# A decoder layer on eight cores: the recurrence's norm made in another phase, store waits on another engine, and six GpSimd operations in another place

## The chip, the cores and the metric

The kernel runs as one program on all 8 cores of one Trainium2 chip. The time is device microseconds (us) of the slowest core; three runs of the kernel before are shown, and one execution of it was profiled.

Engines as the profile names them: PE (matrix products), DVE (VectorE), ACT (ScalarE), POOL (GpSimd), SP (the engine that here issues every DMA transfer). Each engine works off its own instructions in order and waits on semaphores.

## The reference

One layer of a decoder with three groups of heads side by side, for a prompt of 4096 tokens and 8 samples of 8 tokens. What is computed, cut to what matters here:

```
z = rms_norm(x, norm_g) @ w_in
xa, ga, u, gb, q, k, v, gc = split(z)
xc, conv_new = causal_conv(xa, conv_buf, conv_w, conv_b)
ha, h_last   = rg_lru(xc, h0, ...)                 # recurrence over time
ya = ha * silu(ga)
yb, s_re, s_im = s5_ssm(u, s0_re, s0_im, ...)      # complex diagonal state space model
yb = gelu(yb); yb = yb * sigmoid(yb @ glu_w + glu_b) * silu(gb)
q, k = rms_norm per head; yc = three dilated window attentions, combined, * silu(gc)
y = concat(rms_norm(ya, og_a), rms_norm(yb, og_b), rms_norm(yc, og_c))
x = x + y @ w_out
rms_norm(x, g) = x * rsqrt(mean(x * x) + eps) * g
```

Outputs are x and the new states (convolution inputs, recurrence state, state space state, K and V rows). The rms_norm of ya, the recurrence's output, is what this change moves.

## The kernel before, in words

Each core owns 512 prompt tokens and one sample of 8 tokens. The program has five phases, each a block of instruction streams for the five engines; between two phases every engine waits at a barrier, and semaphores are cleared there.

1. **Projection** (`project`, to about 613 us). The tokens are worked off in blocks of 256 (`TB`). Blocks 0 to 15 and the sample block (`SAMPLE`) make xa, u, k and v and run convolution and recurrence; blocks `OWN0`, `OWN0 + 1` and `OWN_S` (the core's own 512 tokens and the 8 sample tokens) make ga, gb, q and gc. Products are split into high and low parts, three matmuls each (L767 to L769). In the own blocks `silu` (ACT) and `gate` (DVE) form ya = ha * silu(ga) in place in `gate_in`; `y_squares` (ACT), `sum_squares` (PE, L802), `y_root` (ACT, L958) and `finish` (DVE, reciprocal L1204 and product L1207) make its norm and write `yaT`. The channels lie in three groups of 128, so `LT` is 3. `yaT` lies over `xa`, whose last columns are stored as the output conv_p, so `finish` waits for that store (`state_out`). At the end the last 8 tokens' q is normed (`qk_mean` L1153, `qk_root` L920, `qk_norm` L1161) and turned by PE (L793), z is gated (`z_sigmoid` L946, `gate_z` L1189), and SP issues the loads of the attention (`first_loads`, then `store_z`, the store of lru_s, then `far_loads`) and waits until all stores have landed (L723).
2. **Attention** (`attend`, about 616 to 715 us). Twelve tiles (u = 0 to 11, three levels of four). A visit of tile u: PE scores it (L1541 or L1533), DVE adds the bias (L1616), ACT takes exponentials (L1644); two visits later PE turns its weights (L1552) and multiplies with v (L1575). Tiles 0 to 3 read K from `kT` directly. For tiles 4 to 11 POOL gathers K into `k_tiles` (L1510, L1508), two buffers, so the gather of tile u waits for the scores of tile u - 2. Before the first gather POOL waits for `far_loads`. After the gathers of tiles 4 and 5 it runs `into_state`: six tensor operations on 128 x 2048 (L1490 to L1495) that make the table `wv` for the state space phase, with `part` in the second half of `cache`, and only then the gather of tile 6.
3. **State space** (`ssm`, about 716 to 818 us). PE turns tables, ACT copies them, DVE runs `history`; at the end `into_state` and `within` (L1882) and `out` (L1891) on PE, `through` on DVE, and four Gelu activations on ACT (L1971).
4. **Gate of the state space part** (`ssm_gate`), 818 to 840 us.
5. **Output product** (`project_out`), from 840 us; it reads `yaT` and `ybT`.

## Time and profile before

| what | value |
|---|---|
| runs of the kernel before | 915.27, 918.89, 921.25 us; median 918.89 |
| the profiled execution's own time | 917.12 us |
| its span (slowest core, core 2) | 914.3 us |
| spans of the eight cores | 904.5 to 914.3 us |
| busy share of the span | PE 87%, PEld 71%, DVE 60%, ACT 49%, POOL 30% |
| mean granted clock of PE, cores | 0.924 (core 2) to 0.938 |
| DMA | 102.49 MB, mean 112 GB/s |

How to read it: the span goes from the first to the last instruction of one core, and the program's own time is some 3 us more. A busy share is a mean over phases that have different limits; the waits inside each phase tell what a change there is worth. PEclk is the share of full speed granted to PE.

### The profile page before, as it was taken

The numbers are of one execution on the slowest core, as the hardware profiler recorded it, in microseconds if no ns is written. First come the engines' busy times: TensorE is split into PE (matmuls) and PEld (weight loads), VectorE is DVE, ScalarE is ACT, GpSimd is POOL, SyncE is SP. The second block draws the span as 40 slices with busy tenths as digits, with TensorE's granted clock in tenths as the row PEclk, the third lists the DMA queues.
The fourth block names the chain that finished last, engine by engine and source line by source line (L and its number), as shares of the span: only waits on it lengthen the run. The fifth ranks groups of instructions, "written<-read, shape, count | busy, mean of one in ns | idle before, by whom it ended". The sixth has DMA issues, their size and how long they took to land. (4 is left out here: it accounts for less than half of the span.)

```text
span 914.3 us, 13534 instructions; the slowest of 8 cores (904.5 to 914.3 us)
## 1 busy us (share of the span) xinstructions
PE 794.0 (87%) x4995; PEld 653.6 (71%) x4995; DVE 545.1 (60%) x1082; ACT 452.2 (49%) x883; POOL 271.7 (30%) x442
## 2 busy tenths in 40 slices
PE   1779999999999999999998989939599579794797
PEld 1778989888888888888885867528495344482684
DVE  3458887573674674673664832447344769846854
ACT  4789888365465364364355433627354311026431
POOL 0122228400588887700000000004950465000300
PEclk9999999999999999999999989968786778797899
DMA  8665533321412412303062301066457621520322
GB/s 234 180 191 178 179 105 104 115 76 61 136 56 87 130 55 92 126 16 101 32 182 81 115 28 29 30 178 227 146 161 217 160 66 27 144 99 20 118 90 110
DMA packets 69710, 102.49 MB, mean 112 GB/s; under 512 B 10490, under 2 KB 58834, under 8 KB 68986
## 3 DMA queue, kind: packets, MB, share of 16 engines
q1 hardware_dynamic: 69644, 101.63, 36.6%
q8 instruction: 39, 0.64, 0.3%
q14 instruction: 27, 0.22, 0.1%
HBM read 81.39 MB, written 19.62 MB: 110 GB/s over the span
## 5 line engine op out<-in xcount | busy, mean ns | idle before, releaser
L767 PE MATMUL tok_ps<-w_hi,x_hi 128*128 128x512 f32 (+2 forms) x512 | 199.2, 389 | 5.7 <-DVE w_lo L1047 3.0
L768 PE MATMUL tok_ps<-w_lo,x_hi 128*128 128x512 f32 (+2 forms) x512 | 193.4, 378 | 0.0
L769 PE MATMUL tok_ps<-w_hi,x_lo 128*128 128x512 f32 (+2 forms) x512 | 192.5, 376 | 0.0
L744 PE MATMUL ch_ps<-x_hi,w_hi 128*128 128x256 f32 (+1 forms) x432 | 131.0, 303 | 20.8 <-DVE w_lo L1047 18.5
L745 PE MATMUL ch_ps<-x_lo,w_hi 128*128 128x256 f32 (+1 forms) x432 | 124.1, 287 | 0.0
L746 PE MATMUL ch_ps<-x_hi,w_lo 128*128 128x256 f32 (+1 forms) x432 | 123.9, 287 | 0.0
L767 PEld LDWEIGHTS tok_ps<-w_hi,x_hi 128*128 128x128 f32 (+1 forms) x512 | 94.5, 185 | 27.1 <-DVE w_lo L1047 3.3
L931 ACT ACTIVATE z<-tok_ps,rs 128x1024 f32<-128x1024 f32 (+2 forms) x38 | 33.9, 908 | 154.4 <-PE tok_ps L769 121.0
L769 PEld LDWEIGHTS tok_ps<-w_hi,x_lo 128*128 128x128 f32 (+1 forms) x512 | 94.6, 185 | 21.7 <-issue 0.3
L768 PEld LDWEIGHTS tok_ps<-w_lo,x_hi 128*128 128x128 f32 (+1 forms) x512 | 94.8, 185 | 20.9 <-issue 0.5
L1095 DVE SCALAR_TENSOR_TENSOR xc<-yaT_xa,few,xc 128x256 f32<-128x256 f32 x144 | 83.2, 581 | 30.2 <-ACT xc L900 26.7
L744 PEld LDWEIGHTS ch_ps<-x_hi,w_hi 128*128 128x128 f32 x432 | 84.2, 195 | 21.8 <-DVE x_lo L1056 18.4
L745 PEld LDWEIGHTS ch_ps<-x_lo,w_hi 128*128 128x128 f32 x432 | 84.7, 196 | 0.8
L746 PEld LDWEIGHTS ch_ps<-x_hi,w_lo 128*128 128x128 f32 x432 | 84.0, 195 | 0.0
L1510 POOL COPY k_tiles<-kT 128x768 f32<-128x768 f32 x4 | 6.1, 1563 | 245.3 <-DMA bias<-in_bias 245.3
L754 PE MATMUL turns_ps<-xc,w_gates 128*128 128x256 f32 x192 | 51.0, 388 | 14.8 <-ACT qT_gates L908 13.3
L587 POOL TENSOR_TENSOR x_lo<-x_raw,x_hi 128x2048 fp32r<-128x2048 f32 x6 | 27.6, 4603 | 111.4 <-ACT x_hi L875 111.4
L1182 DVE COPY kT_stage<-turns_ps 128x384 f32<-128x384 f32 (+1 forms) x21 | 11.3, 538 | 69.3 <-PE turns_ps L793 69.3
L1644 ACT ACTIVATE p<-p,o 128x256 f32<-128x256 f32 (+1 forms) x72 | 33.7, 469 | 33.8 <-DVE o L1616 33.8
L1088 DVE TENSOR_TENSOR yaT_xa<-ch_ps,rs_row 128x256 f32<-128x256 f32 x48 | 19.7, 419 | 51.2 <-PE ch_ps L746 51.2
L754 PEld LDWEIGHTS turns_ps<-xc,w_gates 128*128 128x128 f32 x192 | 33.3, 192 | 19.7 <-issue 14.6
L907 ACT ACTIVATE qT_gates<-turns_ps,few 128x256 f32<-128x256 f32 (+1 forms) x51 | 23.2, 455 | 33.6 <-PE turns_ps L754 32.3
(374 smaller groups left out, 1635.3 us busy)
## 6 DMA issues: line engine op xcount, KB each, us to landing
x_raw<-in_xT SPq DMA_DIRECT2D x16, 1024.0 KB, 7.8
x_tok<-in_x_tok SPq DMA_DIRECT2D x32, 512.0 KB, 5.3
mid_u_all<-z SPq DMA_DIRECT2D x32, 128.0 KB, 2.0
s_cache<-in_w_out SPq DMA_DIRECT2D x8, 512.0 KB, 10.4
mid_v_all<-z SPq DMA_DIRECT2D x20, 192.0 KB, 2.1
mid_kT_all<-kT_stage SPq DMA_DIRECT2D x20, 192.0 KB, 3.7
v_tiles<-mid_v_all SPq DMA_DIRECT2D x20, 192.0 KB, 4.6
s_uh<-mid_u_all SPq DMA_DIRECT2D x4, 896.0 KB
```

The source lines that it names most:

```text
L587: nc.gpsimd.tensor_tensor(lo(b), x_raw[:], hi(b).bitcast(F32), ALU.subtract).then_inc(split_pool, 1)
L744: pe.matmul(out, w_hi[:, k, cols], xh[:, k, 0:n], start=(k == 0), stop=False)
L745: pe.matmul(out, w_hi[:, k, cols], xl[:, k, 0:n], start=False, stop=False)
L746: last = pe.matmul(out, w_lo[:, k, cols], xh[:, k, 0:n], start=False, stop=(k == KT - 1))
L754: last = pe.matmul(gate_ps[:, m, 0:width(b)], wg[:, m, c], conv_out(b, c), start=True, stop=True)
L767: pe.matmul(out, xh, w_hi[:, k, c0:c1], start=(k == 0), stop=False)
L768: pe.matmul(out, xh, w_lo[:, k, c0:c1], start=False, stop=False)
L769: last = pe.matmul(out, xl, w_hi[:, k, c0:c1], start=False, stop=(k == KT - 1))
L907: act.activation(r[:, c, 0:n], gate_ps[:, 0, 0:n], ACT.Tanh, scale=0.5, bias=vec[:, 1, c:c + 1]).then_inc(r_out, 1)
L931: act.activation(z[0:n, s, 0:cols], tok_ps[0:n, v % 2].rearrange("p g n -> p (g n)")[:, 0:cols], ACT.Copy, scale=rs[0:n, rs_col(v):rs_col( ...
L1095: op = v.scalar_tensor_tensor(conv_out(b, c), conv_in(b, c, k), cw[:, c, k:k + 1], conv_out(b, c), ALU.mult, ALU.add)
L1644: act.activation(rows, rows, ACT.Exp, scale=-1.0, bias=o[:, s, D_ATT + h:D_ATT + h + 1], accum_out=o[:, s, D_ATT + HEADS + h:D_ATT + HEADS ...
```

## The change

Three things are done.

**The norm of ya.** `y_squares`, `sum_squares`, `y_root` and `finish` leave the projection. `gate` writes the product straight into `yaT`, so it takes over the wait for the stores of conv_p, conv_s and lru_p, and SP issues these three ahead of the own blocks' weight loads. The state space phase makes the norm: one Square over all 1560 columns (ACT), ones-matmuls on two halves of 260 columns (PE), Ln and Exp with scale -0.5 in place of root and reciprocal (ACT), and three products per half (DVE). The scratch lies in the place of q; the gain comes by one more small load.

**The store waits.** SP no longer waits at the end of the projection. DVE waits for the z and k stores ahead of the attention's first tile, and for the state stores at tile 3.

**The table operations.** Two of the six run in the projection after its last token product, four at the start of the attention's block, ahead of the first gather; none stands between gathers. For this `wv`, `cache` and `o` get their places already in the projection (over `w_hi`).

```diff
@@ gate (DVE, projection)
+                if b == OWN0:
+                    v.wait_ge(state_out, 48)
+                n, at = width(b), (b - OWN0) * TB
                 for c in range(LT):
                     v.wait_ge(dve, done[c])
-                    v.tensor_tensor(gate_in(b, c), gate_in(b, c), conv_out(b, c), ALU.mult).then_inc(gated, 1)
-
-            def finish(b):
-
-                n, at = width(b), (b - OWN0) * TB
-                v.wait_ge(inv_root, b - OWN0 + 1)
-                v.wait_ge(dve, after(v.reciprocal(inv[:, 0:n], inv[:, 0:n])))
-                v.wait_ge(state_out, 48)
-                for c in range(LT):
-                    last = v.scalar_tensor_tensor(yaT[:, c, at:at + n], gate_in(b, c), vec[:, 4, c:c + 1], inv[:, 0:n], ALU.mult, ALU.mult)
-                last.then_inc(finished, 1)
+                    v.tensor_tensor(yaT[:, c, at:at + n], gate_in(b, c), conv_out(b, c), ALU.mult)
@@ PE, projection
-            def sum_squares(b):
-
-                m = b - OWN0
-                pe.wait_ge(y_squared, LT * (m + 1))
-                take_turn(inv_root, m + 1)
-                for c in range(LT):
-                    last = pe.matmul(row_ps[:, 0:width(b)], ones[:], gate_sig(b, c), start=(c == 0), stop=(c == LT - 1),
-                                     skip_group_check=True)
-                last.then_inc(ss_done, 1)
...
-                if b == OWN0 + 1:
-                    sum_squares(OWN0)
-            sum_squares(OWN_S)
             turn(last_tile(OWN_S))
@@ SP, projection
+                if b == OWN0:
+                    sp.wait_ge(ch_out, LT * (SAMPLE + 1))
+                    sp.dma_start(t["conv_p"], xa[:, (HB - 1) % 2, :, TB:]).then_inc(state_out, 16)
+                    sp.dma_start(t["conv_s"], xa_s[:, :, TS:]).then_inc(state_out, 16)
+                    sp.wait_ge(carried, HB)
+                    sp.dma_start(t["lru_p"], carry[:]).then_inc(state_out, 16)
...
             far_loads(sp, t, early)
-            for s in range(SUB):
-                last = max(v for v in BLOCK_OF if slot(v) == s)
-                sp.wait_ge(z_stored[s], z_stored_until(last))
-                sp.wait_ge(k_stored[s], k_outs_until(last))
-            sp.wait_ge(state_out, 64)
@@ GpSimd, projection
             table_steps.append(ssm_tables(nc, pool, T, i32, x_tmp, tab4, falling, size, chain, sines, inverted))
+            pool.wait_ge(z_done, last_tile(OWN_S) + 1)
+            state_weights(nc, pool, keep, early, 0, WEIGHTS_EARLY)
@@ new
+WEIGHTS_EARLY = 2
+def state_weights(nc, pool, keep, early, a, b):
...
+    steps = ((wv[:, 0], X1, re, ALU.mult), (part, X2, im, ALU.mult), (wv[:, 0], wv[:, 0], part, ALU.add),
+             (wv[:, 1], X1, im, ALU.mult), (part, X2, re, ALU.mult), (wv[:, 1], wv[:, 1], part, ALU.subtract))
+    for n in range(a, b):
+        if n:
+            pool.wait_ge(weighed, n)
+        nc.gpsimd.tensor_tensor(*steps[n]).then_inc(weighed, 1)
@@ GpSimd, attention
+            state_weights(nc, pool, keep, early, WEIGHTS_EARLY, 6)
             pool.wait_ge(first_loaded, 16)
             pool.wait_ge(near_loaded, 16)
             pool.wait_ge(far_loaded, 48)
...
-                if tile.u == len(TILES) // 3 + SLOTS:
-                    into_state()
@@ DVE, attention
+            for j in range(SUB):
+                last = max(v for v in BLOCK_OF if slot(v) == j)
+                dve.wait_ge(keep[f"z_stored{j}"], z_stored_until(last))
+                dve.wait_ge(keep[f"k_stored{j}"], k_outs_until(last))
             def visit(tile, back):
+                if tile is not None and tile.u == UNROLL - 1:
+                    dve.wait_ge(keep["state_stored"], 64)
@@ state space phase: SP, PE
+            sp.dma_start(ya_gain[:], t["lru_vec"][:, 4]).then_inc(ya_gain_loaded, 16)
...
+                for c in range(LT):
+                    last = pe.matmul(s1_ps[:, 0:half], ones[:], y_sq[:, c, n * half:(n + 1) * half], start=(c == 0), stop=(c == LT - 1))
+                last.then_inc(ya_summed, 1)
...
             into_state(3)
+            sum_squares(0)
...
                 out(b)
+                if b == 0:
+                    sum_squares(1)
@@ state space phase: ACT
             sample.copy_out(act)
+            act.wait_ge(sample.q_masked, PAIRS)
+            act.activation(y_sq.rearrange("p c n -> p (c n)"), yaT.rearrange("p c n -> p (c n)"), ACT.Square).then_inc(ya_squared, 1)
+            act.wait_ge(ya_set, 2)
+
+            def inverse(n):
+                act.wait_ge(ya_summed, n + 1)
+                if n:
+                    act.wait_ge(ya_normed, n)
+                act.activation(y_inv, s1_ps[:, 0:half], ACT.Ln, scale=1.0 / D_LRU, bias=s_eps[:]).then_inc(ya_log, 1)
+                act.wait_ge(ya_log, n + 1)
+                act.activation(y_inv, y_inv, ACT.Exp, scale=-0.5).then_inc(ya_inv, 1)
+            inverse(0)
+            inverse(1)
@@ state space phase: DVE
+            def norm_ya(n):
+                v.wait_ge(ya_inv, n + 1)
+                v.wait_ge(ya_gain_loaded, 16)
+                for c in range(LT):
+                    at = slice(n * half, (n + 1) * half)
+                    last = v.scalar_tensor_tensor(yaT[:, c, at], yaT[:, c, at], ya_gain[:, c:c + 1], y_inv, ALU.mult, ALU.mult)
+                last.then_inc(ya_normed, 1)
...
             for b in range(FOUR):
                 through(b)
+                if b == 1:
+                    norm_ya(0)
...
             last.then_inc(last_h, 1)
+            norm_ya(1)
```

Where the instructions stand, in the program's order. Line numbers are each kernel's own; a name behind "waits" is the semaphore (in the later phases a name from an earlier phase may stand for a semaphore that was cleared and used again).

POOL from the end of the projection (L391 is its last instruction there) to the gather of tile 6, before (L60 is the barrier; L1490 to L1495 are the six table operations, L1510 the gathers of tiles 4 and 5, then 6):

```order
L391 UNCONDITIONAL_BRANCH [waits chain]
L60 ISA [waits barrier_Pool_Activation_PE_DVE_SP_gather]
L1476 UNCONDITIONAL_BRANCH [waits barrier_Pool_Activation_PE_DVE_SP_gather]
L1510 COPY k_tiles<-kT 128x3x256 [waits far_loaded,near_loaded,first_loaded]
L1510 COPY k_tiles<-kT 128x3x256
L1490 TENSOR_TENSOR s_wv<-s_x,s_un 128x2048
L1491 TENSOR_TENSOR s_cache<-s_x,s_un 128x2048 [waits w_loaded0]
L1492 TENSOR_TENSOR s_wv<-s_wv,s_cache 128x2048 [waits w_loaded0]
L1493 TENSOR_TENSOR s_wv<-s_x,s_un 128x2048 [waits w_loaded0]
L1494 TENSOR_TENSOR s_cache<-s_x,s_un 128x2048 [waits w_loaded0]
L1495 TENSOR_TENSOR s_wv<-s_wv,s_cache 128x2048 [waits w_loaded0]
L1510 COPY k_tiles<-kT 128x3x256 [waits xa_w_loaded0,w_loaded0]
```

POOL in the same stretch of the changed kernel (L1332 are the six table operations, L1464 the gathers of tiles 4 to 7):

```order
L1332 TENSOR_TENSOR s_wv<-s_x,s_un 128x2048 [waits z_done,chain]
L1332 TENSOR_TENSOR s_cache<-s_x,s_un 128x2048 [waits weighed]
L391 UNCONDITIONAL_BRANCH
L60 ISA [waits barrier_Pool_Activation_PE_DVE_SP_gather]
L1445 UNCONDITIONAL_BRANCH [waits barrier_Pool_Activation_PE_DVE_SP_gather]
L1332 TENSOR_TENSOR s_wv<-s_wv,s_cache 128x2048 [waits weighed]
L1332 TENSOR_TENSOR s_wv<-s_x,s_un 128x2048 [waits weighed]
L1332 TENSOR_TENSOR s_cache<-s_x,s_un 128x2048 [waits weighed]
L1332 TENSOR_TENSOR s_wv<-s_wv,s_cache 128x2048 [waits weighed]
L1464 COPY k_tiles<-kT 128x3x256 [waits far_loaded,near_loaded,first_loaded]
L1464 COPY k_tiles<-kT 128x3x256
L1464 COPY k_tiles<-kT 128x3x256 [waits w_loaded2] x2
```

Two table operations now stand ahead of the phase's end and four ahead of the first gather; the gather of tile 6 follows that of tile 5 with only its wait on the scores.

SP at the same phase end, before (out_lru_s is the last store, the last three loads are far_loads; L391 ends the phase):

```order
L717 DMA out_lru_s<-few 128x3 [waits carried]
L1401 DMA kT<-mid_kT_all 128x3x1920
L1402 DMA bias<-in_bias_p 128x1536
L1403 DMA bias<-in_bias 128x960
L391 UNCONDITIONAL_BRANCH [waits k_stored1,z_stored1,state_stored,k_stored0,z_stored0]
```

and in the changed kernel:

```order
L719 DMA out_lru_s<-few 128x3 [waits carried]
L1373 DMA kT<-mid_kT_all 128x3x1920
L1374 DMA bias<-in_bias_p 128x1536
L1375 DMA bias<-in_bias 128x960
L391 UNCONDITIONAL_BRANCH
```

The transfers are the same; the wait at the phase's end is gone.

ACT in the state space phase, before, around the copy of the sample's attention (s_place<-s_s), to the four Gelus:

```order
L1950 ACTIVATE s_lags_z<-s_stage 16x512 [waits xa_w_loaded0] x4
L2341 ACTIVATE s_place<-s_s 48x384 [waits r_out]
L1971 ACT_TABLE_LOAD
L1971 ACTIVATE s_place<-s_stage 65x4x8x16 [waits xs_loaded] x2
L1971 ACTIVATE s_place<-s_pair 65x4x8x16 [waits xs_loaded] x2
```

and in the changed kernel, behind that copy (qT_gates holds the squares and the inverse root, s_s is the sum in PSUM; xa_w_loaded0 is here the semaphore that norm_ya raises, w_loaded0 that of the sums):

```order
L1956 ACTIVATE qT_gates<-yaT_xa 128x1560 [waits ch_done]
L1963 ACT_TABLE_LOAD [waits w_loaded0]
L1963 ACTIVATE qT_gates<-s_s,s_eps 128x260 [waits v_loaded1]
L1965 ACT_TABLE_LOAD
L1965 ACTIVATE qT_gates<-qT_gates 128x260 [waits w_loaded1]
L1963 ACT_TABLE_LOAD [waits xa_w_loaded0]
L1963 ACTIVATE qT_gates<-s_s,s_eps 128x260 [waits w_loaded0]
L1965 ACT_TABLE_LOAD
L1965 ACTIVATE qT_gates<-qT_gates 128x260 [waits w_loaded1]
L1971 ACT_TABLE_LOAD
L1971 ACTIVATE s_place<-s_stage 65x4x8x16 [waits squared] x2
L1971 ACTIVATE s_place<-s_pair 65x4x8x16 [waits squared] x2
```

Between the sample's copy and the Gelus stand one Square, two pairs of Ln and Exp, and a table load ahead of each of the four; the Gelus' own table load now follows the second Exp.

## Rows read from the trace of the kernel before

**Rows 1.** Timeline of PE, projection's end: start, length, line, operation, count, [idle before <-releaser].

```profile
583.32 1.53 PE L802 MATMUL turns_ps<-x_raw,ones 128*128 128x256 f32 x6 [0.74 <-DVE qT_gates L1177]
...
595.81 0.49 PE L793 MATMUL turns_ps<-ident,qk_n 128*128 128x128 f32 x3
...
615.94 2.93 PE L1541 MATMUL s_ps<-kT,qT_gates 64*128 64x256 f32 x12 [6.80 <-PEq L61]
```

**Rows 2.** Timeline of DVE, projection's end.

```profile
596.34 0.56 DVE L1177 COPY qT_gates<-turns_ps 128x384 f32<-128x384 f32 x1 [3.58 <-PE turns_ps L793]
...
598.59 1.28 DVE L1207 SCALAR_TENSOR_TENSOR yaT_xa<-x_tok,few,x_raw 128x256 f32<-128x256 f32 x3
...
605.20 0.54 DVE L1153 TENSOR_TENSOR qk_n<-z 8x384 f32<-8x384 f32 x1
...
609.41 0.88 DVE L1189 TENSOR_TENSOR z<-z,w_ring 8x256 f32<-8x256 f32 x2 [0.80 <-ACT w_ring L946]
```

**Rows 3.** Timeline of ACT, projection's end.

```profile
601.61 1.09 ACT L931 ACTIVATE z<-tok_ps,rs 8x1024 f32<-8x1024 f32 x1
...
607.25 1.28 ACT L946 ACT_TABLE_LOAD   x1
...
608.55 0.83 ACT L946 ACTIVATE w_ring<-z 8x256 f32<-8x256 f32 x2
```

**Rows 4.** Timeline of SP (DMA issues), projection's end.

```profile
599.49 2.58 SPq L1382 DMA_DIRECT2D v_tiles<-mid_v_all  x4
...
610.32 0.29 SPq L624 DMA_DIRECT2D mid_gb_own<-z  x1
...
612.64 0.42 SPq L1403 DMA_DIRECT2D bias<-in_bias  x1
```

**Rows 5.** Waits of the SP queue, 440 to 620: us in total, times, longest.

```profile
SPq L723 <- DMA out_lru_s<-few: 1.4, 1, 1.4
```

**Rows 6.** Timeline of POOL in the attention.

```profile
629.37 3.12 POOL L1510 COPY k_tiles<-kT 128x768 f32<-128x768 f32 x2 [245.27 <-DMA bias<-in_bias]
...
632.46 3.68 POOL L1490 TENSOR_TENSOR s_wv<-s_x,s_un 128x2048 f32<-128x2048 f32 x1
...
656.65 3.01 POOL L1510 COPY k_tiles<-kT 128x768 f32<-128x768 f32 x2
```

**Rows 7.** Timeline of PE in the attention.

```profile
636.46 1.57 PE L1541 MATMUL s_ps<-k_tiles,q_tiles 64*128 64x256 f32 x12
...
646.31 1.48 PE L1552 MATMUL pT_ps<-ident,p 128*128 128x128 f32 x12
...
658.22 2.93 PE L1541 MATMUL s_ps<-k_tiles,q_tiles 64*128 64x256 f32 x12 [10.43 <-POOL k_tiles L1510]
...
673.38 1.48 PE L1552 MATMUL pT_ps<-ident,p 128*128 128x128 f32 x12
```

**Rows 8.** Busy by stretch: PE, PEld, DVE, ACT, POOL; PEclk, DMA, GB/s.

```profile
600.00:608.00 8.00, 2.29 (x9) 1.85 (x9) 5.35 (x10) 3.79 (x6) 0.00 (x0) 0.57 1.02 363
613.00:628.00 15.00, 11.51 (x60) 9.30 (x60) 7.84 (x36) 8.47 (x30) 0.00 (x0) 0.60 0.83 279
647.00:668.00 21.00, 10.57 (x53) 9.33 (x52) 4.62 (x16) 6.79 (x24) 16.16 (x8) 0.63 0.30 95
```

**Rows 9.** Timeline of PE, end of the state space phase.

```profile
807.35 1.91 PE L1882 MATMUL s_pair<-s_u_dm,s_uT 128*65 128x128 f32 x16
...
810.23 3.71 PE L1891 MATMUL s_stage<-s_rr,s_table_h 128*65 128x128 f32 x32 [0.96 <-DVE s_table_h L2058]
```

**Rows 10.** Timeline of ACT, state space phase.

```profile
817.47 0.59 ACT L1971 ACTIVATE s_place<-s_pair 65x512 f32<-65x512 f32 x1 [1.15 <-PE s_pair L1891]
```

**Rows 11.** Timeline of POOL, start of the state space phase.

```profile
732.62 1.49 POOL L1776 TENSOR_TENSOR s_cs<-s_cs,s_turns 128x256 f32<-128x256 f32 x1
...
734.19 0.63 POOL L1776 TENSOR_TENSOR s_uT<-s_cs,s_turns 128x256 f32<-128x256 f32 x1
```

**Rows 12.** Timeline of DVE, start of the state space phase.

```profile
732.03 1.59 DVE L1729 TENSOR_TENSOR s_rr<-s_rr,s_lags_z 128x1024 f32<-128x1024 f32 x1
```

More of the change, by code:

```diff
@@ L1294, in _ @@
             copy_turned(last_tile(OWN_S))
-            finish(OWN_S)
 Q16 = OWN // 16
@@ L1367, in early_places @@
         f = Frame(nc, ctx, quiet=True)
-        f.sb("low_place", [P, LOW_ROOM])
-        return early_buffers(f)
+        places = late_buffers(f)
+        places.update(early_buffers(f))
+        return places
 def load_v(sp, t, early, tile):
@@ L1426, in attend @@
         k = f.sb("k_tiles", [P, SLOTS, PAIRS, LANES * K16])
-        part = late["cache"][:, 1, 0:GROUPS * CH * GC].rearrange("p (g c e) -> p g c e", g=GROUPS, c=CH)
-        down_c, x12 = (keep["tables"][n] for n in ("down_c", "x12"))
-        wv = late["wv"]
         pT = f.sb("pT", [P, HEADS, 2, P])
```

74 lines of the change are left out of this document (29 added, 45 removed).

## The prediction, made before the changed kernel had run

> **What bounds the kernel now.** On the page PE is the busiest engine, so what counts is where PE stands still, and the change touches two such places. I read PE's timeline there first, then those of the engines that it waits for.
>
> The first is the end of the projection. PE finishes its last token product at 595.81, when it begins to turn q, and scores the attention's first tile at 615.94, after 6.80 us of standing at the barrier [rows 1]. In between run the norm's pieces (DVE writes `yaT` at 598.59), the 8 sample tokens' q norm from 605.20, and the gating of z, which ends at 609.41 + 0.88 = 610.29 [rows 2]. Then SP issues the last store and the far loads until 612.64 + 0.42 = 613.06 [rows 4], waits 1.4 us for the state's store to land [rows 5], and 615.94 - 614.46 = 1.48 us later PE starts.
>
> The second is tile 6. PE turned tile 4's weights at 646.31, was free at 647.79, and scored tile 6 only at 658.22: 10.43 us of waiting for `k_tiles` [rows 7]. POOL gathered tiles 4 and 5 at 629.37, then ran the six table operations from 632.46 until the gather at 656.65 [rows 6]. The stretch around it shows a granted clock of 0.63 [rows 8]: the pause also costs speed.
>
> **The change, part by part.** Times are those of the old trace; I move each step.
>
> *Projection's end.* The first sum of squares (0.74 us of wait and 1.53 us of matmuls at 583.32, partly overlapped) stood between token products [rows 1]; without it the rest starts 1.9 us sooner, so PE turns q at 593.9. It takes 0.49, DVE copies the result in 0.56 [rows 1, 2], and both do so once more: 596.2. ACT's copy of z (1.09 us [rows 3]) used to sit behind a root that waited for `finish`; now it follows the token product and is done by 595.4. From the start of `qk_mean` to the end of `gate_z` the old trace took 610.29 - 605.20 = 5.09 us [rows 2]. The q root now needs a table load, but it stands ahead of the wait, beside `qk_mean`. So z is gated at 601.3, and I take 601.0, since ACT had one more root in that stretch before. SP's first loads, which ended at 599.49 + 2.58 = 602.07 [rows 4], end at 600.2 and don't hold this up. Store, state and far loads take 613.06 - 610.32 = 2.74 us of issue: 603.75. Nothing is waited for, the barrier takes its 1.48: 605.2, which is **10.7 us** sooner.
>
> What could be last instead: POOL's two early operations start at 593.9 and take 3.7 us each alone [rows 6], so to 601.4. POOL is slower beside DVE: the 128x256 product took 1.49 us while DVE ran its own until 732.03 + 1.59 = 733.62 [rows 12], and 0.63 right after [rows 11], a factor of 2.4. The Trainium skill says the same (GPSIMD Engine Reference, Specifications: GpSimd shares its SBUF interfaces with VectorE and suffers beside instructions with two SBUF inputs). By these rows both operations slowed throughout would end at 611.7; DVE has only some 3 us of work there, so I take 601.4 + 1.8 = 603.2, just under SP's 603.75. DVE's new wait for the z stores is queued behind the first loads, which kept DMA full through 608 [rows 8] and so will until about 606.5; DVE's first work needs most of PE's first score (2.93 us [rows 1]) and so comes some 2 us behind 605.2. I take 0.2 for this and book **-10.5**; bounds -7 (POOL or the stores last) and -11.5.
>
> *Far loads and tile 4.* They had landed at 629.37 [rows 6], 16.3 us after their last issue at 613.06 [rows 4], with DMA at a share of 0.83 from 613 to 628 [rows 8]; they began some 5 us after the first burst had ended. Now they follow it at once: 606.5 and some 16 us of transfer give 622.5. POOL's four operations take 656.65 - 632.46 - 7.5 = 16.7 us [rows 6] from 605.4: 622.1. So the first gather (half of 3.12 us [rows 6]) ends at 622.5 + 1.6 = 624.1. PE wants tile 4 at 636.46 - 615.94 = 20.5 us after its start [rows 1, 7], at 625.9. It holds with 1.8 us to spare; each us of lateness beyond that costs one, and the clock after it.
>
> *Tile 6.* Its gather (1.5 us) now follows tile 4's scores and is ready in time. From scoring tile 4 to turning it took 646.31 - 636.46 = 9.85 us at full clock. Tile 6 scored at 647.79 is then turned at 657.6 rather than 673.38 [rows 7]: **-15.7**, of which 10.4 is the wait and 5.3 the half-speed visits behind it. Bounds: -10.4 if the clock falls anyway, -16. The cache, v and o transfers are crowded into a shorter time: **+0.5**, bounds 0 and 3.
>
> *Moved stores of conv_p, conv_s and lru_p.* Three issues on SP ahead of weight loads that waited for DVE anyway. Nothing, bounds 0 and 1.
>
> *State space phase.* One more small load ahead of the history's u: **+0.4** (an issue [rows 4]). Square and the two memsets have idle time to lie in: ACT waited for PE there [rows 10]. Then the chain. Sum 0 on PE stands ahead of `within` at 807.35 [rows 9] and takes some 1.45 us (1.53 in rows 1): 808.8. The compiled order shows a table load ahead of each Ln and each Exp, 1.28 us each [rows 3]; 0.45 for an activation is my estimate from the 0.59 of a wider one [rows 10]. Load, Ln, load, Exp: 812.3. DVE's three products, 1.28 us [rows 2]: 813.6. The second load waits for them: load, Ln, load, Exp, and Gelu's load, no longer hidden: 818.35. Four Gelus at 0.5: 820.4. Before, the last ended at 817.47 + 0.59 = 818.06: **+2.4**. PE gains about 1.8 from two sums and stays behind ACT: `out` began at 810.23 [rows 9]. Bounds of the phase +1.5 and +5.
>
> The Trainium skill (ScalarE: Activation LUTs, Table sets) has Ln then Exp as one load, since one set holds both; by it two loads of 1.28 us would fall away, 893.4 us in all, which the compiled order speaks against.
>
> **Sum**: -10.5 - 15.7 + 0.5 + 0.4 + 2.4 = -22.9. The profiled execution's own time was 917.1: 894.2. The median of the runs shown is 1.8 above it, so 918.9 - 22.9 = **896.0 us**.
>
> **The rivals.**
> 1. *As forecast*: 896.0, within 889 to 900. Chance 0.64.
> 2. *The stall moves to tile 4*. Far loads land hardly sooner, since DMA limits them and the tables wait in front. For it: bursts now back to back. Against: DMA sat idle between them. If they land at 629.4 as before, PE waits 629.4 + 1.6 - 625.9 = 5.1 us: 901; with the clock falling again, 904. Chance 0.17.
> 3. *The phase end is given back*: POOL at 611.7 (both operations slowed 2.4 times) plus 1.48 puts the start at 613.2, 7.8 us later than I have it; tile 4 moves along: 904. For it rows 11, against it DVE's few us of work. Chance 0.09.
> 4. *Not faster: the four table operations beside the running attention slow down as in rows 11.* 16.7 us become 40, the first gather ends at 647.4, PE waits 21.5 us at tile 4 and 5.3 us go to the clock: 896 + 27 = 923. It decides against the change from a factor of about 2.2. Against it: the operation at 632.46 took 3.68 us with the attention running [rows 6], where DVE reads PSUM. Chance 0.03.
> 5. *A table switch costs twice its load.* The five new switches of the chain would then cost 5 x 1.3 = 6.5 us more: 902.5. Against it: at 607.25 a load took 1.28 us and the activation began at 608.55, 0.02 us behind it [rows 3]. Chance 0.04. The Trainium skill (ScalarE: Activation LUTs, What ACT_TABLE_LOAD costs) speaks for this one: it puts a switch at about 2.66 us with a drain.
> 6. *Better*: no crowding, stores early, loads shared: 888. Chance 0.03.
>
> **How the numbers follow.** The first three and the fifth lie within 889 to 904, bar half of the third: some 0.9 by my chances, which I trust only to 0.8. A difference under about 1% can't be told from none in this kernel: 909.7 and below is faster. All but rival 4 and the worst pile-up of bounds are: faster 0.94, same 0.03, slower 0.03.
>
> **What would show it.** In the new trace: SP's end near 603.8 and PE's first score near 605; POOL's fourth table operation done near 622 and the gather's releaser a DMA of `bias`; no PE wait at tile 6 and PEclk near 1.0 there; the attention some 26 us shorter in absolute end; ACT with five loads around 808 to 818 and the Gelus ending about 2.4 us later against the phase's start. Wrong if PE waits over 3 us at tile 4, if POOL is the last at the barrier, or if the new ACT chain costs over 5 us.

## The result, and the profile after

| | before | after |
|---|---|---|
| time, median of the runs shown | 917.5 us | 904.1 us |
| profiled execution's own time | 917.12 us | 901.44 us |
| its slowest core | core 2, 914.3 us | core 1, 899.4 us |
| mean span of its eight cores | 908.6 us | 896.4 us |

The ratio is 0.9855, with a 95% interval of 0.9821 to 0.9889: 1.45% faster, some 13.3 us, where 22.9 were forecast. 904.1 is just past the upper end of the range. Ratios, here and below, leave out executions in which one die ran at a lower clock; the profile of the norm alone is one of these, so its span is not given and its long wait is read on a core of the other die.

Rows of before are core 2's, so core 2 is read here too. Its timeline of VectorE (start, duration, what was done, and in brackets the wait ahead of it) at the projection's end, which answers to [rows 2]:

```profile
592.79 0.56 DVE L1141 COPY qT_gates<-turns_ps 128x384 f32<-128x384 f32 x1 [3.76 <-PE turns_ps L790]
594.05 0.56 DVE L1141 COPY qT_gates<-turns_ps 128x384 f32<-128x384 f32 x1 [0.70 <-PE turns_ps L790]
594.52 2.12 DVE L1117 TENSOR_TENSOR qk_n<-z 8x384 f32<-8x384 f32 x1
596.67 0.54 DVE L1118 TENSOR_REDUCE qk_ss<-qk_n 8x6 f32<-8x384 f32 x1
597.25 2.94 DVE L1119 TENSOR_SCALAR qk_ss<-qk_ss 8x6 f32<-8x6 f32 x1
...
602.60 0.88 DVE L1153 TENSOR_TENSOR z<-z,w_ring 8x256 f32<-8x256 f32 x2 [0.80 <-ACT w_ring L929]
```

GpSimd's timeline of the same core, from there to the gathers, which answers to [rows 6]:

```profile
592.57 3.66 POOL L1332 TENSOR_TENSOR s_wv<-s_x,s_un 128x2048 f32<-128x2048 f32 x1 [209.50 <-PE tok_ps L766]
596.31 3.85 POOL L1332 TENSOR_TENSOR s_cache<-s_x,s_un 128x2048 f32<-128x2048 f32 x1
607.53 4.51 POOL L1332 TENSOR_TENSOR s_wv<-s_wv,s_cache 128x2048 f32<-128x2048 f32 x1 [7.37 <-POOLq L61]
...
619.61 4.54 POOL L1332 TENSOR_TENSOR s_wv<-s_wv,s_cache 128x2048 f32<-128x2048 f32 x1
624.10 3.16 POOL L1464 COPY k_tiles<-kT 128x768 f32<-128x768 f32 x2
```

Read the two together. GpSimd's two early operations take 3.66 and 3.85 us, nearly what they take alone. VectorE's product of 8x384 takes 2.12 us for 0.54, and its scaling of 8x6 takes 2.94 for 0.16, the latter until 600.19, when GpSimd's second operation ends (596.31 + 3.85 = 600.16). The reduce between them keeps its 0.54. That is 1.58 + 2.78 = 4.4 us more on the chain that ends at the barrier. The lengths are the same on all eight cores, within 0.01 us.

PE's timeline (the turn of q with which the tail begins, the first score, tiles 4 to 6), which answers to [rows 1] and [rows 7], and PE's clock there, which answers to [rows 8]:

```profile
592.26 0.49 PE L790 MATMUL turns_ps<-ident,qk_n 128*128 128x128 f32 x3
...
607.54 2.93 PE L1495 MATMUL s_ps<-kT,qT_gates 64*128 64x256 f32 x12 [5.21 <-PEq L61]
...
627.54 1.57 PE L1495 MATMUL s_ps<-k_tiles,q_tiles 64*128 64x256 f32 x12
633.17 1.57 PE L1495 MATMUL s_ps<-k_tiles,q_tiles 64*128 64x256 f32 x12
638.81 1.57 PE L1495 MATMUL s_ps<-k_tiles,q_tiles 64*128 64x256 f32 x12
```

```profile
core 2: us, PE busy (x) PEld busy (x) DVE busy (x) ACT busy (x) POOL busy (x), PEclk, DMA share, GB/s
608.00:625.00 17.00, 16.43 (x110) 13.68 (x109) 12.02 (x53) 12.52 (x44) 16.77 (x5) 0.78 0.86 256
625.00:645.00 20.00, 19.91 (x172) 17.92 (x173) 13.41 (x49) 15.19 (x53) 9.21 (x7) 1.00 0.69 214
```

The first score comes at 607.54 where 615.94 stood. Tiles 4 and 6, at 627.54 and 638.81, wait for nothing, and from 625 on PE has its full clock (1.00; 0.78 from 608 to 625). The stall is gone.

ScalarE's timeline at the end of the state space phase, which answers to [rows 10], and PE's right behind it:

```profile
785.86 1.28 ACT L1963 ACT_TABLE_LOAD   x1 [25.25 <-PE s_s L1906]
787.16 0.48 ACT L1963 ACTIVATE qT_gates<-s_s,s_eps 128x260 f32<-128x260 f32 x1
787.65 1.28 ACT L1965 ACT_TABLE_LOAD   x1
788.95 0.42 ACT L1965 ACTIVATE qT_gates<-qT_gates 128x260 f32<-128x260 f32 x1
790.77 1.28 ACT L1963 ACT_TABLE_LOAD   x1 [1.40 <-DVE yaT_xa L2065]
...
794.29 1.28 ACT L1971 ACT_TABLE_LOAD   x1
795.58 1.08 ACT L1971 ACTIVATE s_place<-s_stage 65x512 f32<-65x512 f32 x2
```

```profile
797.93 0.68 PE L2141 MATMUL s_s<-ident,s_place 65*128 65x65 f32 x8 [1.72 <-PEq L2085]
798.91 2.78 PE L2150 MATMUL s_pair<-s_cache,s_rr 128*65 128x256 f32 x8 [0.29 <-ACT s_rr L2173]
```

Five loads of 1.28 us stand ahead of the Gelus, as forecast. PE then waits 1.72 us for the gate where it had waited 0.58, and the gate's first product takes 2.78 us; the same product took 1.94 before the change.

For all eight cores, I took from the timelines five lengths and their means (us): *tail*, from PE's turn of q for the first tile of the last full block to the first score (20.1 on core 2 by [rows 1]); *stall*, PE's wait for gathered keys; *attention*, first score to the next phase's first matmul; *Gelu*, from the last history reduce to the last Gelu; *gate*, from there to the output product's first operation.

| kernel | ratio to before (interval) | tail | stall | attention | Gelu | gate | mean span |
|---|---|---|---|---|---|---|---|
| before | 1 | 20.5 | 10.7 | 97.1 | 26.7 | 22.7 | 908.6 |
| changed | 0.9855 (0.9821 to 0.9889) | 15.4 | 0 | 85.4 | 29.1 | 24.2 | 896.4 |
| store waits alone | 0.9983 (0.9940 to 1.0025) | 18.6 | 13.2 | 101.8 | 26.6 | 22.7 | 908.8 |
| norm alone | 0.9992 (0.9949 to 1.0035) | 18.3 | 9.2 | 96.2 | 29.3 | 24.2 | - |
| table operations alone | 0.9877 (0.9808 to 0.9947) | 25.0 | 0 | 84.7 | 26.6 | 22.7 | 897.9 |
| changed, norm back | 0.9852 (0.9791 to 0.9912) | 23.1 | 0 | 85.5 | 26.4 | 22.7 | 897.0 |
| none early | 0.9877 (0.9856 to 0.9899) | 11.7 | 2.3 | 89.7 | 29.0 | 24.4 | 895.7 |
| tables behind the gathers | 0.9809 (0.9782 to 0.9836) | 12.4 | 0 | 86.2 | 29.4 | 24.2 | 891.9 |
| norm in the wait | 0.9828 (0.9762 to 0.9894) | 15.5 | 0 | 85.2 | 26.4 | 22.8 | 892.8 |
| norm without functions | 0.9819 (0.9787 to 0.9851) | 15.5 | 0 | 85.6 | 28.2 | 22.8 | 892.2 |
| both moved | 0.9785 (0.9748 to 0.9822) | 12.1 | 0 | 87.1 | 26.4 | 22.8 | 889.7 |
| and ScalarE's queue | 0.9756 (0.9714 to 0.9799) | 10.5 | 1.8 | 88.7 | 26.1 | 22.8 | 891.7 |
| and a later cache load | 0.9801 (0.9744 to 0.9858) | 11.2 | 0.3 | 87.1 | 26.6 | 22.8 | 887.7 |
| changed, later cache load | 0.9842 (0.9790 to 0.9894) | 15.4 | 0.2 | 84.9 | 29.0 | 24.4 | 895.7 |

The lengths repeat far better than the times (the Gelu and gate columns to some 0.6 us); the start of the tail moves by 6 us and more from core to core, and the spans with it. The mean span is that of the one profiled execution; its mean over all executions behind a ratio is given where it says something else.

### The profile page after: what moved, and what is told of

It is laid out like the page before. It is cut to its first block and busy times, and to the rows that moved or that the text cites. A ratio compares the mean times of both kernels' runs of the same rounds, so it can differ in the third digit from the quotient of the medians.

```text
span 899.4 us, 13510 instructions; the slowest of 8 cores (892.1 to 899.4 us)
## 1 busy us (share of the span) xinstructions
PE 786.9 (87%) x4989; PEld 646.7 (72%) x4989; DVE 547.3 (61%) x1076; ACT 454.5 (51%) x878; POOL 271.7 (30%) x444
## 5 line engine op out<-in xcount | busy, mean ns | idle before, releaser
L741 PEld LDWEIGHTS ch_ps<-x_hi,w_hi 128*128 128x128 f32 x432 | 83.7, 194 | 20.2 <-DVE x_lo L1020 16.7
L1059 DVE SCALAR_TENSOR_TENSOR xc<-yaT_xa,few,xc 128x256 f32<-128x256 f32 x144 | 81.1, 567 | 26.5 <-ACT xc L883 23.1
L1332 POOL TENSOR_TENSOR s_wv<-s_x,s_un 128x2048 f32<-128x2048 f32 x2 | 7.3, 3664 | 212.1 <-PE tok_ps L766 212.0
L751 PE MATMUL turns_ps<-xc,w_gates 128*128 128x256 f32 x192 | 51.2, 390 | 12.2 <-ACT qT_gates L891 10.6
L1146 DVE COPY kT_stage<-turns_ps 128x384 f32<-128x384 f32 (+1 forms) x21 | 11.3, 538 | 64.9 <-PE turns_ps L790 64.9
L751 PEld LDWEIGHTS turns_ps<-xc,w_gates 128*128 128x128 f32 x192 | 33.4, 192 | 16.9 <-issue 11.8
```

Source lines behind the costliest of these rows:

```text
L741: pe.matmul(out, w_hi[:, k, cols], xh[:, k, 0:n], start=(k == 0), stop=False)
L751: last = pe.matmul(gate_ps[:, m, 0:width(b)], wg[:, m, c], conv_out(b, c), start=True, stop=True)
L1059: op = v.scalar_tensor_tensor(conv_out(b, c), conv_in(b, c, k), cw[:, c, k:k + 1], conv_out(b, c), ALU.mult, ALU.add)
```

## The experiments

### One part at a time

Store waits alone: the kernel before with this.

```diff
             far_loads(sp, t, early)
-            for s in range(SUB):
-                last = max(v for v in BLOCK_OF if slot(v) == s)
-                sp.wait_ge(z_stored[s], z_stored_until(last))
-                sp.wait_ge(k_stored[s], k_outs_until(last))
-            sp.wait_ge(state_out, 64)
...
         def _(dve):
+            for j in range(SUB):
+                last = max(v for v in BLOCK_OF if slot(v) == j)
+                dve.wait_ge(keep[f"z_stored{j}"], z_stored_until(last))
+                dve.wait_ge(keep[f"k_stored{j}"], k_outs_until(last))
```

VectorE's wait for the state stores ahead of tile 3 moves with them, as in the change.

> The kernel before with only the waits for the projection's stores moved from SyncE to the attention's VectorE. Theory 1 (the three parts add up, and each is worth what its own place in the trace shows): SyncE's last wait of 1.4 us goes, and VectorE's last norm operation, at 611.0, is next to end, so the first score comes 1.5 to 2.5 us sooner and the time falls by 2 us, to about 915.5; nothing changes behind it. Rival (most of the 5.4 us by which the changed kernel's attention starts sooner is the waits'): 5 us sooner, 912.

The tail falls by 1.9 us, as theory 1 had it, but the time doesn't: PE's stall at tile 6 grows from 10.7 to 13.2 us on the mean of the cores (the attention grows by 4.7 us in all; the rest of that was not traced). GpSimd's first gather starts when the far loads have landed, and the table operations behind it set when tile 6 is ready, so an earlier start of the attention is waited away there. What this part gives is only worth something once the stall is gone.

Norm alone: the kernel before with the diff's parts on the norm.

```diff
-                        sum_squares(OWN_S - 1)
...
-                    finish(OWN0)
-                    finish(OWN0 + 1)
...
+            inverse(0)
+            inverse(1)
```

> The kernel before with only the recurrence norm moved to the state space phase (and the convolution's stores ahead of it). Theory 1: no table operation of GpSimd runs in the projection's tail, so VectorE's operations there keep 0.54 and 0.16 us, and PE's last turn and the first score come 7 to 9 us sooner than in the kernel before, less what SyncE's store waits keep (they are still there). The end of the state space phase costs what the changed kernel shows, 4.1 us from the last history reduce to the output product. Sum -3 to -5, 913. Rival (the 4.1 us come from something else of the changed kernel, as a colder TensorE after its shorter attention): the phase end costs under 1.5 us and the time falls to 910.

Theory 1's sizes hold at the end of the state space phase (Gelu 29.3, gate 24.2), so the rival falls. But the time stays (0.9992) where -3 to -5 us were expected: the tail gives 2.2 us, not 7 to 9. SyncE's waits on core 2 (engine, line, what it waited for, us, times, longest):

```profile
SPq L713 <- PE tok_ps L769: 7.5, 1, 7.5
SPq L723 <- DMA out_lru_s<-few: 5.5, 1, 5.5
```

The wait for the state's store, 1.4 us before [rows 5], is 5.5 us: the stores are issued sooner behind the same first loads and land no sooner. What the norm frees in the tail, that wait takes.

Table operations alone: the kernel before with two of the six in the projection's tail and four at the attention's start.

```diff
+            pool.wait_ge(z_done, last_tile(OWN_S) + 1)
+            state_weights(nc, pool, keep, early, 0, WEIGHTS_EARLY)
...
-                if tile.u == len(TILES) // 3 + SLOTS:
-                    into_state()
```

> The kernel before with only GpSimd's six table operations moved, two of them into the projection's tail. Theory 1 (GpSimd's operation holds VectorE): in the tail VectorE's q norm operations are held to the ends of GpSimd's two, some 2 to 4 us more ahead of the attention; in the attention the stall of 10 us at tile 6 goes, 12 us on the mean of the cores. Sum -8 to -10, 909. Rival (GpSimd does not hold VectorE; the tail of the changed kernel is long for another reason): no loss in the tail, -12, 905.

The stall goes and the attention falls from 97.1 to 84.7 us; the tail grows from 20.5 to 25.0. Core 2's VectorE and GpSimd there:

```profile
595.98 1.74 DVE L1206 RECIPROCAL x_raw<-x_raw 128x256 f32<-128x256 f32 x1
597.76 5.67 DVE L1209 SCALAR_TENSOR_TENSOR yaT_xa<-x_tok,few,x_raw 128x256 f32<-128x256 f32 x3
...
607.09 1.27 DVE L1209 SCALAR_TENSOR_TENSOR yaT_xa<-x_tok,few,x_raw 128x256 f32<-128x256 f32 x3
```

```profile
595.29 3.66 POOL L1381 TENSOR_TENSOR s_wv<-s_x,s_un 128x2048 f32<-128x2048 f32 x1 [212.76 <-PE tok_ps L771]
599.03 3.72 POOL L1381 TENSOR_TENSOR s_cache<-s_x,s_un 128x2048 f32<-128x2048 f32 x1
```

The norm's three products take 5.67 us beside GpSimd and 1.27 without it: 4.4 us again, on other operations. The reciprocal beside the first GpSimd operation keeps its 1.74 (1.75 without GpSimd).

Norm back: the changed kernel with the norm in the projection, so store waits and table operations moved.

```diff
+                        sum_squares(OWN_S - 1)
...
+                    finish(OWN0)
+                    finish(OWN0 + 1)
...
-            inverse(0)
-            inverse(1)
```

> The changed kernel with the recurrence norm put back into the projection; store waits and table operations stay moved. Theory 1: the end of the state space phase has its 4.1 us back, the projection's tail has the norm's roots and multiplications again, beside GpSimd's two operations, which hold them too: 5 us or more. Sum within 2 us of the changed kernel, 905 +- 2: the moved norm is worth next to nothing. Rival (the moved norm carries the gain of the phase end): 5 us or more above the changed kernel, 909 or more.

0.9852 against the changed kernel's 0.9855. The moved norm takes 7.7 us out of the tail and puts 4.2 us (2.7 and 1.5) into the end of the state space phase; these would leave a gain of 3.5 us. Some 2 us more are lost ahead of the tail, where PE waits for the own blocks' weights. On core 0, the changed kernel, then this one:

```profile
528.38 0.79 PE L764 MATMUL tok_ps<-w_hi,x_hi 128*128 128x512 f32 x1 [3.96 <-DVE w_lo L1011]
```

```profile
524.17 0.79 PE L764 MATMUL tok_ps<-w_hi,x_hi 128*128 128x512 f32 x1 [2.44 <-DVE w_lo L1044]
```

On the mean of the cores this wait is 4.5 us in the changed kernel and 2.4 here; it is 4.1 to 5.9 us in the ten kernels with the norm moved and 2.4 to 2.6 in the four without. With the norm moved, the stores of conv_p, conv_s and lru_p are issued ahead of the last three of these weight loads, and the first of the three lands 5.7 us after its issue on the mean and not 3.3 (5.4 to 6.5 in the ten kernels, 3.2 to 3.3 in the four). No run moves the stores alone, so that they are the cause is likely and not shown. That leaves 1.4 us for the moved norm. The ratios don't show it; the mean spans differ by 0.6 us, or by 2.1 over all executions behind the ratios (895.5 and 897.6). A gain of 1 or 2 us from this part is likely, then, and not shown.

### Is VectorE held by GpSimd?

```diff
-WEIGHTS_EARLY = 2
+WEIGHTS_EARLY = 0
```

> The changed kernel with none of GpSimd's six table operations in the projection's tail: all six run at the start of the attention. Theory 1 (a GpSimd operation holds VectorE's operations in SBUF until it ends): VectorE's q norm multiplication takes 0.54 us again and its scaling of 8x6 takes 0.16 us, so PE's turns come 11.0 us ahead of the first score and not 15.4, 4.4 us won. The gathers end 6 us after tile 4 wants them: PE waits 6 us there, with 0 to 3 us of a lower clock behind it. Sum +2 to +5, 908. Rival (VectorE was slow for another reason): the tail stays at 15.4 us and the time is 911 or more.

VectorE's timeline on core 3, the same operations as in the first fence:

```profile
594.25 0.54 DVE L1117 TENSOR_TENSOR qk_n<-z 8x384 f32<-8x384 f32 x1
594.82 0.54 DVE L1118 TENSOR_REDUCE qk_ss<-qk_n 8x6 f32<-8x384 f32 x1
595.39 0.16 DVE L1119 TENSOR_SCALAR qk_ss<-qk_ss 8x6 f32<-8x6 f32 x1
```

All are back to their own times, and the tail is 11.3 us on two cores and 11.7 on the mean, where the prediction had 11.3 (593.9 to 605.2). So the two early operations cost 3.7 to 4.1 us of tail, and the rival falls. But the time is no better (0.9877), as the attention gives 4.3 us back; two pieces, which overlap, stand in it: 2.3 us of PE's wait at tile 4, and 3.0 us because VectorE's first operation now follows the first score by 5.2 us and not 2.2. The next experiment shows why.

Tables behind the gathers:

```diff
-            state_weights(nc, pool, keep, early, WEIGHTS_EARLY, 6)
...
                 last.then_inc(k_copied, 1)
+            pool.wait_ge(k_copied, 2 * len(TILES) // 3)
+            state_weights(nc, pool, keep, early, 0, 6)
```

The two operations in the projection are left out too, the scratch lies over `kT`, and the cache load of tile 7 no longer waits for them.

> The changed kernel with all six table operations behind GpSimd's last gather of the attention, their scratch in the keys' buffer, which is free by then. Theory 1: the tail of the projection takes 11.0 us from PE's second turn to the first score and not 15.4, no PE wait at tiles 4 to 6, GpSimd done some 5 us ahead of the attention's end, VectorE not held, since its operations there read PSUM. Sum -4.4, 900. Rival (they hold VectorE there, or end too late): the attention is 3 to 5 us longer and nothing is won, 904.

0.9809, as expected, with the mean span 4.5 us under the changed kernel's (the two intervals just overlap). GpSimd ran them from 660.21 to 684.30 on core 2, in time. They are free there. But the tail is 12.4 us and not 11.0, and the attention 0.8 us longer. VectorE's first operation of the attention on core 2:

```profile
609.04 0.42 DVE L1573 CUSTOM_DVE_ANT_0 p<-s_ps,bias 128x256 f32<-128x256 f32 x1 [12.71 <-DMA mid_gc_own<-z]
```

This is the wait for the stores that the change moved to VectorE. In the changed kernel it was hidden (VectorE's first operation waited for PE on all cores). With the tail 3.0 us shorter, the stores, queued behind the first loads, land after the first score: VectorE's first operation follows it by 4.7 us on the mean.

### What the norm costs at the end of the state space phase

Norm in the wait: squares, sums, functions and products in PE's wait for the history rows.

```diff
             for k in range(STAGE_LHS, STAGE_TABLE):
                 stage(k, turn_weights)
+            pe.wait_ge(ya_squared, 1)
+            pe.wait_ge(ya_set, 2)
+            for n in range(2):
+                for c in range(LT):
+                    last = pe.matmul((s1_ps, s0_ps)[n][:, 0:half], ones[:], y_sq[:, c, n * half:(n + 1) * half], start=(c == 0), stop=(c == LT - 1))
+                last.then_inc(ya_summed, 1)
             pe.wait_ge(table_step, 3)
...
-            sum_squares(0)
...
-            inverse(0)
-            inverse(1)
```

> The changed kernel with the recurrence norm's squares, sums, logarithms, exponentials and multiplications at the start of the state space phase, where TensorE waits 12 to 16 us for the history rows. Theory 1 (the cost of the moved norm is its place on the chain at the phase's end): last history reduce to last Gelu 26.7 us as in the kernel before and not 29.1, Gelu to output product 22.7 and not 24.2, nothing added at the start. Sum -4, 900. Rival (the norm's work is too long for the wait, VectorE begins its first history product late): 2 to 3 us are added there and only 1 to 2 us are won.

Gelu 26.4 and gate 22.8, as before the change, and the phase's start costs nothing (22.5 us to the first history product, 23.4 in the changed kernel, 22.6 before). VectorE's products on core 2, and its first history product behind them:

```profile
708.64 6.20 DVE L1996 SCALAR_TENSOR_TENSOR yaT_xa<-yaT_xa,s_ya_gain,s_uT 128x260 f32<-128x260 f32 x6
717.57 1.09 DVE L1986 TENSOR_TENSOR s_chunked<-s_pair,s_turns 128x896 f32<-128x896 f32 x1 [2.74 <-PE s_pair L1823]
```

The six took 2.6 us in the changed kernel (core 1, at the phase's end, GpSimd idle) and take 6.20 here, beside GpSimd's table steps. It costs nothing, since VectorE still waits 2.74 us for PE. The ratio, 0.9828, lies within the changed kernel's interval, so the gain is read from these lengths and from the mean span (3.6 us less), not from the time.

Norm without functions:

```diff
-                act.activation(y_inv, s1_ps[:, 0:half], ACT.Ln, scale=1.0 / D_LRU, bias=s_eps[:]).then_inc(ya_log, 1)
+                act.activation(y_inv, s1_ps[:, 0:half], ACT.Copy, scale=1.0 / D_LRU).then_inc(ya_log, 1)
...
-                act.activation(y_inv, y_inv, ACT.Exp, scale=-0.5).then_inc(ya_inv, 1)
+                act.activation(y_inv, y_inv, ACT.Copy, scale=0.5).then_inc(ya_inv, 1)
```

> The changed kernel with the norm's logarithm and exponential replaced by plain copies of the same size, which need no table; the inverse root is left out. Theory 1 (of the 4.1 us at the end of the phase, TensorE's 1.5 us of sums and VectorE's 1.3 us lie on the chain, and the table loads only delay the Gelus): reduce to Gelu 28 us, Gelu to output product 22.7 to 24.2, sum -1 to -2.6, 902.5. Rival (the four further table loads of 1.28 us are the whole cost): reduce to Gelu 26.7 and Gelu to output product 22.7, -4.1, 900.

Between the theories: Gelu 28.2, gate 22.8, 2.3 us won. So of the norm's 4.2 us at this place 1.9 are work (PE's sums, VectorE's products, the one load that is left, for Gelu), 0.9 the four further loads ahead of the Gelus, and 1.4 the clock. PE's clock on core 2, the changed kernel, then this one:

```profile
798.00:806.00 8.00, 7.71 (x39) 5.04 (x40) 2.13 (x4) 3.49 (x6) 0.00 (x0) 0.79 0.03 3
```

```profile
798.00:806.00 8.00, 7.12 (x56) 5.87 (x55) 1.70 (x5) 4.47 (x8) 0.10 (x1) 1.00 0.03 3
```

Where PE waits 1.72 us for the late Gelus, its clock is 0.79 over this stretch; where it waits 0.59, it stays at 1.00, and the gate is 1.4 us shorter. In the 8 us behind the last Gelu the five kernels with the long wait have 0.79 on 37 of their 40 cores, the nine with a wait of 0.58 or 0.59 have 1.00 on all 72. Core 3 of the changed kernel is one of the three exceptions. It waits 1.72 us too, and keeps its clock:

```profile
802.00:810.00 8.00, 6.58 (x40) 4.30 (x40) 3.48 (x6) 4.25 (x9) 0.10 (x1) 1.00 0.03 3
```

Its gate is 1.6 us shorter than the other cores' and as long as before the change. So the gate's extra time is the clock's alone, and the long wait makes the fall likely, not certain.

### Together, and on to the store wait

Both moved: the last two moves in one kernel.

> The changed kernel with both moves at once: the six table operations behind the last gather, and the recurrence norm in TensorE's wait for the history rows. Theory 1 (the two costs lie at different places and add up): the changed kernel's time less 3.7 us for the one and 4 us for the other, 896.5, ratio 0.977. Rival (what one gives is taken back behind it): no better than the table operations alone, 900.

0.9785: they add up within the interval (the forecast for this run was 0.977).

ScalarE's queue:

```diff
             first_loads(sp, t, early)
-            store_z(last_tile(OWN_S))
             sp.wait_ge(carried, HB + 1)
...
+                act.wait_ge(gated_z, w - V_OWN + 1)
+                act.dma_start(t["gb_own"][at, :], z[0:n, s, 0:D_SSM]).then_inc(z_stored[s], 16)
+                act.dma_start(t["gc_own"][at, :], z[0:n, s, D_SSM + D_ATT:]).then_inc(z_stored[s], 16)
```

GpSimd also waits for the z and k stores before its first gather, which SyncE's queue order had covered.

> The kernel with both moves, and the last two z stores issued by ScalarE on its own DMA queue instead of SyncE's; the far loads then follow the first loads without waiting for the gated z. Theory 1 (with the table operations out of the tail, the moved store wait decides: the stores queue behind 3 MB of first loads in SyncE's queue, and VectorE waits for them 7.5 to 12.7 us): VectorE's first operation of the attention follows the first score by 3 us as in the changed kernel, and the end of the projection no longer waits for SyncE's three far loads, so from PE's second turn to the first score 8.5 us instead of 11 to 14. Sum -3 to -5 against both moves, 892.5. Rival (the transfers are full there whoever issues them): VectorE waits as long as before, for the stores or for the keys, and the time is within 1 us of both moves.

The best ratio of all, 0.9756, though its interval overlaps that of both moved. The profiled execution is its longest (902.45 us), with a mean span 2.0 us above that of both moved; over all executions behind the ratios it is 1.3 us below (887.6 and 888.9). The parts speak for half of theory 1. The tail falls from 12.1 to 10.5 us, and to 9.1 to 9.7 on four cores. On the others SyncE's issues are slow; core 1's, while its first loads are still being moved:

```profile
597.79 1.59 SPq L1370 DMA_DIRECT2D bias<-in_bias_p  x1
...
603.66 2.21 SPq L1380 DMA_DIRECT2D bias<-in_bias_p  x1
605.92 0.74 SPq L1381 DMA_DIRECT2D bias<-in_bias  x1
```

VectorE's first operation follows the first score by 3.6 us (both moved: 4.5), where 3 was expected. The transfers themselves are crowded (DMA share 1.02 on core 6 from 598 to 606), so another queue helps only a little. The rest of what the tail gives is lost at tile 4, where PE waits for keys again, 1.6 to 4.95 us on four cores and 1.8 on the mean. Core 5:

```profile
625.85 1.65 PE L1503 MATMUL s_ps<-k_tiles,q_tiles 64*128 64x256 f32 x6 [4.95 <-POOL k_tiles L1470]
```

GpSimd's gather begins at 624.27 there, behind the load of `bias`: the attention starts sooner and the far loads don't land as much sooner. What is left of these waits was not tried further.

Later cache load, in this kernel and in the changed one:

```diff
-... 9: (1, (CACHE // 2, CACHE))}
+... 11: (1, (CACHE // 2, CACHE))}
```

> The same with the last quarter of the cache loads issued at tile 11 instead of 9. Theory 1 (the 1.25 MB of that quarter delay the stores of the outputs for which VectorE waits near the attention's end): VectorE's waits for the output stores fall from 7 us in all to under 3, the attention is 2 to 3 us shorter, 890. Rival (TensorE's half clock sets the pace of the last four tiles): waits go, the length of the attention stays within 1 us.

> The changed kernel with the last quarter of the cache loads issued at tile 11 instead of 9, and nothing else. Theory 1: VectorE's waits for output stores in the attention (7.1 us on core 1) fall under 3 us and the attention from 85.4 to 83 us on the mean of the cores, time -2.4, 901.7. Rival (half clock sets the pace): attention 85, time as the changed kernel.

In the changed kernel VectorE's waits for output stores over the attention, 8.1 to 11.5 us on the eight cores, fall to 3.1 to 7.6, and the attention only from 85.4 to 84.9 us. The rival holds in that these waits are not on PE's path. The changed kernel's ratio stays within its interval. With ScalarE's queue the ratio is 0.9801 for 0.9756, just above that kernel's interval, and the two intervals overlap; 890 us was expected, and no gain is seen.

## Why the prediction missed

**Projection's end (-8.8 forecast in the tail, -5.1 measured).** This is the step that failed: "POOL is slower beside DVE ... so I take 601.4 + 1.8 = 603.2". It had the direction wrong. GpSimd kept its pace, and VectorE waited for it, 4.4 us on the path by the rows and 3.7 by the lengths. Without the two early operations the tail is 11.3 to 11.7 us, where the prediction's own times give 11.3, so the rest of the step holds. Its reading of SyncE was right too: SyncE's last issue ended at 605.82 + 0.42 = 606.24 on core 2, 1.30 us ahead of the first score, and the store waits were hidden in the changed kernel. Rival 3 named the right place with the wrong engine: GpSimd was done at 600.16, not at 611.7. That its 904 is the measured time is luck, since it comes from a start 7.8 us late, where 3.7 us were lost here and the rest elsewhere.

The prediction put the Trainium skill beside this (GPSIMD Engine Reference, Specifications: GpSimd shares its SBUF interfaces with VectorE, with contention against VectorE instructions that have two SBUF inputs). The contention is in these traces; that GpSimd is the one to lose by it was the prediction's reading. GpSimd took 3.66 and 3.85 us, 0.19 us lost at most, against VectorE's 2.12 for 0.54 and 2.94 for 0.16. The same slip sits in the price. In [rows 11] and [rows 12] VectorE's product had begun first, at 732.03, and ended at 733.62; GpSimd's of 128x256 began at 732.62 and ended at 732.62 + 1.49 = 734.11, 0.49 us behind it, where 0.63 is its own length. That is the same hold the other way round, a wait until one instruction of the other engine ends. It is not a factor of 2.4 by which 3.7 us can be multiplied.

**Moved stores (nothing forecast, bounds 0 and 1).** This term failed too. PE's wait for the own blocks' weights is 1.9 us longer than before (4.5 and 2.6), so the 1.9 us that the missing sum of squares was to give ahead of the tail don't appear: the tail starts 0.3 us sooner on the mean of the cores. That mean alone would show little, since the start moves by more from core to core; the wait does.

**Tile 6 (-15.7 and +0.5 forecast).** On core 2 the attention went from 100.3 to 85.4 us, -14.9, which is the forecast's -15.2. On the mean of the cores it is -11.7. The stall itself was 9.7 to 11.8 us on the eight cores and is gone on all. The 5.3 us of half clock behind it were core 2's: its granted clock from 660 to 680 was 0.76, on core 1 it was 1.00, and core 1's attention was 93.6 us long. The term was mis-sized by taking the slowest core's rows for what every core would win. After the change another core is the slowest, 3.0 us above the mean where core 2 had been 5.7 above it.

**Far loads and tile 4.** Right: four operations took 16.6 us (607.53 to 624.15; forecast 16.7), the first gathers followed at once, and tile 4 waited for nothing. No wait stands ahead of the gather in GpSimd's rows, where the forecast had a DMA of `bias`, so the loads had landed sooner than the forecast's 16 us. Rivals 2 and 4 are out for this kernel; the wait at tile 4 that rival 2 priced came where the tail was made shorter still (2.3 us with none early, 1.8 with ScalarE's queue).

**Crowding (+0.5).** Not seen by itself: core 2's attention missed the forecast by 0.3 us in all.

**State space phase (+2.8 forecast, +4.9 measured: 0.8, 2.4, 1.5 and 0.2 between them).** The chain to the Gelus was +2.4 on the mean, as worked out, with five loads of 1.28 us each and the activation 0.02 us behind; rival 5 is out. What the prediction left out is that PE, waiting 1.1 us longer for the Gelus, loses its clock on seven of the eight cores: 1.4 to 1.5 us in the gate on the mean. The 0.8 at the start (the history rows later) varies by 4 us between cores and was not seen in the other kernels with the same loads (22.0 to 22.3 us from the phase's start to the first history product in four of them); I take it for chance.

**The sum.** Forecast: -1.9 ahead of the tail, -8.8 in it, +0.2 for the stores, -15.2 in the attention, +2.8 behind it, together -22.9. Measured on the mean of the cores: -0.3, -5.1, -11.7 and +4.9, together -12.2, which is what the mean span fell by; the measured time fell by 13.3. So 3.7 us are the held VectorE, 3.5 the half clock that only some cores had, 2.1 the end of the state space phase, and 1.6 the start of the tail.

**The three parts don't add up when made alone** (-0.2%, -0.1% and -1.2%), because each of the first two only feeds a wait: the table operations' stall takes the store waits' gain, the store waits take the norm's. Of the whole -1.45%, the store waits and the table operations together make -1.48%; the norm adds nothing that the ratios can tell.

## What to carry to other kernels

Before moving GpSimd work into a gap, look at what VectorE does there, and count each of its products and scalings in SBUF as ended no sooner than the GpSimd operation that was already running; the safe places are where VectorE reads PSUM or has slack. Put moved work where the critical engine waits for a transfer anyway: the same norm cost 4.2 us at the end of a phase and nothing at its start. Look also at what the moved stores and loads now stand ahead of. Price a stall per core, not from the slowest one, and when a stretch gets shorter ask first which hidden wait (here a store behind 3 MB of loads) comes out.

## What the runs showed of the hardware

- A GpSimd tensor_tensor of 128x2048 in SBUF (3.7 us) holds VectorE's tensor_tensor, scalar_tensor_tensor and tensor_scalar in SBUF, down to one of 8x6 (2.94 us for 0.16), until it ends; on all eight cores of the changed kernel VectorE's ended 0.02 us behind GpSimd's. VectorE's tensor_reduce (0.54) and reciprocal (1.74) beside it, and its operations that read PSUM in the attention (0.42), kept their times. GpSimd lost 0 to 0.19 us. It cost 4.4 us twice, and 3.6 us where VectorE's six products stood beside GpSimd's smaller steps.
- The other way round, in the kernel before, a GpSimd product of 128x256 that begins beside a running VectorE product ends 0.49 us behind it (1.49 us for 0.63, rows 11 and 12).
- A wait of PE of 1.72 us ahead of the gate went with a granted clock of 0.79 behind it on 37 of 40 cores, one of 0.58 or 0.59 us with 1.00 on 72 of 72. So short a pause went with 1.6 us more in the gate, and on the cores that kept their clock with none.
- SyncE's issue of a load of `bias` took 0.61 us on core 2 of the changed kernel and up to 3.08 us (core 5 with the tables behind the gathers) while its earlier loads were still being moved. A slow issue there also delays the barrier.
